# Expert passes regrouped: six passes of three experts in place of three passes of four

## What was changed

```diff
@@ def pass_plan():
     wide = [[(i, 96), (56 + i, 32)] for i in range(8)]
-    middle = [[(r, 64), (r + 1, 64)] for r in range(8, 44, 2)]
-    light = [[(r + j, 32) for j in range(4)] for r in range(44, 56, 4)]
+    middle = [[(r, 64), (r + 1, 64)] for r in range(8, 38, 2)]
+    light = [[(38 + j, 64), (44 + j, 32), (50 + j, 32)] for j in range(6)]
     plain = wide + middle
-    for at, four in zip((0, 11, 22), light):
-        plain.insert(at, four)
+    for at, three in zip((2, 6, 11, 15, 20, 24), light):
+        plain.insert(at, three)
     return plain
@@ the pass loop of TensorE
-                        for x, f in enumerate(fills):
-                            if x >= 2:
-                                pe.wait_ge(S[("fill_act", "fill_dve")[f % 2]], (filled(q + 1, f - 2) + 1) // 2)
-                            fill(q + 1, f)
+                        def fill_some(part):
+
+                            for x, f in part:
+                                if x >= 2:
+                                    pe.wait_ge(S[("fill_act", "fill_dve")[f % 2]], (filled(q + 1, f - 2) + 1) // 2)
+                                fill(q + 1, f)
+
+                        turns = list(enumerate(fills))
+                        fill_some(turns[:3])
+                        if p and not fills:
+                            combine(p - 1)
                         pe.wait_ge(S["hh_full"], l * NP + p + 1)
                         for f in range(2):
                             last = pe.transpose(W0[:, f * P:(f + 1) * P], hh[:, f:FF:2], ident)
                         if last_of(p):
                             last = slot_weights(q + 1)
                         last.then_inc(S["tr_full"], 1)
-                        if p:
+                        if p and fills:
                             combine(p - 1)
+                        fill_some(turns[3:])
                         pe.wait_ge(S["hT_full"], hT_at(p) + 1)
```

## What the kernel has to compute

```python
def one_block(args):
    tok, w, e = args
    xb = x_pad[tok]
    hb = jax.nn.silu(xb @ wg[e]) * (xb @ wu[e])
    return (hb @ wd[e]) * w[:, None]
...
def moe(h, router_w, router_b, wg, wu, wd, swg, swu, swd):
    ...
    routed = routed_experts(x, eidx, w.astype(x.dtype), wg, wu, wd)
    shared = (jax.nn.silu(x @ swg) * (x @ swu)) @ swd
    return (routed + shared).reshape(B, S, D)
```

## The kernel as it stood

| | before |
|---|---|
| median of 3 runs | 1595.33 us (1592.98 to 1602.84) |
| profiled execution, its own time | 1602.87 us |
| its span | 1600.8 us |
| PE busy | 1483.1 us (93%) |
| PEld, DVE, ACT busy | 757.5, 413.9, 387.2 us |
| mean granted clock of TensorE | 0.962 |
| DMA | 509.57 MB, mean 318 GB/s |
| gate and up matmuls, L1822 | 422.9 us |
| down matmuls, L1853 | 211.6 us |
| gather, L1763 | 148.6 us |
| 297.30 to 481.50 us (layer 0, passes 0 to 10) | PE busy 182.95 of 184.20 us, DMA 403 GB/s |
| 530.00 to 672.50 us (layer 0, later passes) | PE busy 142.50 of 142.50 us, DMA 414 GB/s |

### One profiled run, no edit

The page is one execution under the profiler, slowest core; times in us unless marked ns, Lnnn a source line. Parts: engine busy times, 40 slices in busy tenths (PEclk is TensorE's granted clock), DMA queues, the critical chain, the costliest instruction groups (busy, mean ns, idle before and its releaser), DMA issues.

```text
span 1600.8 us, 20538 instructions
## 1 busy us (share of the span) xinstructions
PE 1483.1 (93%) x8192; PEld 757.5 (47%) x8192; DVE 413.9 (26%) x978; ACT 387.2 (24%) x1077; POOL 49.3 (3%) x86
## 2 busy tenths in 40 slices
PE   5997998899998899999899989989999999999895
PEld 2444665454453445444345445554444444544433
DVE  2116515121221212211253233432121112211113
ACT  2114404122221112121244212412222211212112
POOL 0000301000000000000100000100000000000000
PEclk9998899999999999999889998999999999999997
DMA  9977514899998999999942243188999999998971
GB/s 396 365 282 290 181 63 164 343 417 421 420 419 322 421 421 418 381 398 421 393 158 105 106 161 115 60 336 342 421 421 420 388 377 421 420 421 343 423 323 33
DMA packets 65888, 509.57 MB, mean 318 GB/s; under 512 B 7776, under 2 KB 8048, under 8 KB 10208
## 3 DMA queue, kind: packets, MB, share of 16 engines
q1 hardware_dynamic: 62064, 490.17, 74.9%
q0 software_dynamic: 3728, 18.07, 3.1%
HBM read 499.16 MB, written 11.01 MB: 319 GB/s over the span
## 4 chain that ended last, share of the span: by engine, by line
PE 80%; DMA 9%; ACT 3%; DVE 3%; issue 2%; SPq 1%; PEld 1%; PEldq 1%; ACTq 0%; DVEq 0%
PE bank L1822 24%; PE banks L1853 11%; DMA s_gu_ring<-in_moe_wu_dram 9%; PE banks L1763 7%; PE banks L426 5%; PE banks L1023 3%; PE ybank L1785 3%; PE banks L1785 3%; PE bank L1788 3%; PE banks L646 3%; PE bank L480 2%; PE banks L1051 2%; PE bank L492 1%; PE bank L1773 1%; PE banks L1028 1%
## 5 line engine op out<-in xcount | busy, mean ns | idle before, releaser
L1822 PE MATMUL bank<-s_gu_ring,s_hbuf 128*32 128x512 f32 (+1 forms) x2560 | 422.9, 613 | 31.6 <-DMA s_gu_ring<-in_moe_wu_dram 31.6
L1822 PEld LDWEIGHTS bank<-s_gu_ring,s_hbuf 128*32 128x32 f32 (+1 forms) x2560 | 134.9, 125 | 310.4 <-issue 310.4
L1853 PE MATMUL banks<-s_dn_ring,s_hTs 128*32 128x512 f32 (+1 forms) x1280 | 211.6, 597 | 2.4 <-ACT s_hTs L1899 2.4
L1951 DVE TENSOR_TENSOR s_ylo<-banks,s_yhi 128x512 fp32r<-128x512 f32 x116 | 80.3, 692 | 338.8 <-ACT s_yhi L1907 338.8
L1763 PE MATMUL banks<-s_sel,s_htok 128*128 128x512 f32 (+2 forms) x640 | 148.6, 381 | 0.5 <-issue 0.5
L1763 PEld LDWEIGHTS banks<-s_sel,s_htok 128*128 128x128 f32 x640 | 110.0, 188 | 61.6 <-issue 45.0
L1907 ACT CAST s_yhi<-banks 128x512 fp32r<-128x512 f32 x116 | 68.0, 586 | 282.0 <-PE banks L1853 282.0
L1946 DVE SCALAR_TENSOR_TENSOR s_hh<-s_sg,s_wsl,bank 128x256 f32<-128x256 f32 x58 | 27.9, 480 | 371.2 <-ACT s_sg L1891 371.2
L1891 ACT ACTIVATE s_sg<-bank 128x256 f32<-128x256 f32 x58 | 22.3, 385 | 410.5 <-PE bank L1822 410.5
L1853 PEld LDWEIGHTS banks<-s_dn_ring,s_hTs 128*32 128x32 f32 (+1 forms) x1280 | 58.8, 122 | 123.7 <-issue 120.9
L1933 DVE COPY s_hbuf<-banks 128x512 f32<-128x512 f32 (+1 forms) x60 | 40.4, 674 | 110.1 <-PE banks L1763 110.1
(11 more groups left out here) (414 smaller groups left out, 1518.0 us busy)
## 6 DMA issues: line engine op xcount, KB each, us to landing
s_gu_ring<-in_moe_wg_dram SPq DMA_DIRECT2D x128, 1024.0 KB, 13.5
s_gu_ring<-in_moe_wu_dram SPq DMA_DIRECT2D x128, 1024.0 KB, 15.6
s_dn_ring<-in_moe_wd_dram SPq DMA_DIRECT2D x128, 1024.0 KB, 14.8
s_gu_ring<-in_ada_w_dram SPq DMA_DIRECT2D x24, 2048.0 KB, 11.9
s_gu_ring<-in_win_dram SPq DMA_DIRECT2D x6, 2048.0 KB, 12.3
s_gu_ring<-in_wqkv_dram SPq DMA_DIRECT2D x3, 2048.0 KB, 20.1
s_gu_ring<-in_wo_dram SPq DMA_DIRECT2D x2, 2048.0 KB, 7.9
s_gu_ring<-in_shared_up_dram SPq DMA_DIRECT2D x2, 2048.0 KB, 13.4
```

Of the source, the lines that this page charges most:

```text
L1822: last = pe.matmul(W0[o:o + n, :], tokens_of(p, k)[:, o:o + n], w[:, k, :, :], start=(k == 0), stop=(k == KC - 1))
L1853: last = pe.matmul((W1, W2)[half][o:o + n, :], hTs[:, f, o:o + n], dn_ring[:, dn_of[(l, r)][0], w0:w0 + 512], start=(f == 0), stop=(f == 1))
L1951: dve.tensor_tensor(ylo[:, half, :], (W1, W2)[half], yhi[:, half, :].bitcast(F32), ALU.subtract).then_inc(S["y_low"], 1)
```

## Timing with the edit

Run time went up by 8.2%.

The kernel after takes 1727.15 us (median of 4 runs, 1725.4 to 1729.94) against 1594.15 us of the kernel before in the same comparison: a ratio of 1.0816, 95% interval 1.078 to 1.0853, 133 us slower. The profiled execution of after took 1729.94 us, with a span of 1728.0 us.

What follows compares the result with a forecast made beforehand. The prediction took TensorE to bound the expert stage. From 1595 us it added 167 for mixed widths and took off 38 for removed waits and slow matmuls, giving 1724, lowered to 1715 us for overlap; range 1640 to 1755.

Steps and rivals of the forecast that it cites:

- The main cause: New expert passes: 64-wide and 32-wide column tiles do not run side by side; 13.9 us more a pass.
- The step from one change of width in the trace of before: Expert projections: a late weight load at 448.24 and 0.15 us extra were read as two widths not running side by side.
- The split: Each new pass: 8 + 4 steps taking two turns add 10.3 us; 24 width changes of 0.15 us add 3.6.
- The term: Mixed widths in the new expert passes: 13.9 us more a pass, 167 us over twelve passes.
- The gain: Expert weight stream: nearly all 31.6 us of gate-and-up weight waits removed, perhaps 8 us of slow matmuls too; about 38 us.
- The sums ahead of the transposes: Expert passes: they cover 6.0 us of waits for hh but leave the copy behind the transposes uncovered; counted as zero.
- The step that failed: Whole kernel, final step: the changes may overlap a little, so 1724 us was lowered to 1715.
- The sum: Whole kernel: 1595 + 167 - 38 = 1724 us, before any allowance for overlap.

## Afterwards

### Why the prediction was right, and where its terms were off

**The main cause, as predicted.** The change makes the kernel 133 us slower because its twelve new passes mix a 64-wide with two 32-wide column tiles, and TensorE does not run a 64-wide tile beside 32-wide ones: the gate and up projection of such a pass takes 15.88 us in place of 6.87, the down projection 7.92 in place of 3.57. With the same plan and the same loads but the 64-slot expert cut into two 32-wide tiles, the passes took 6.87 and 3.57 us and the kernel 0.9925 of before; with mixed widths put into sixteen passes of the kernel before, and nothing else, it took 211 us more (one run). These two show the cause from both sides.

**The step from one change of width in the trace of before.** The prediction read a weight load that waited for the matmuls of another width to end, took it to mean that two widths take turns, and put a new pass at 13.9 us more: 12 steps of 0.86 us and 24 changes of 0.15. Measured: 13.4 us. It called this the one place where the width changes. There are five in each layer of before; the other four come right behind waits for expert weights, and in the second layer the same place shows the same 7.02 us (at 1229.44 us). The reading was right all the same, though it stood on one load. The split held too: with each width in one block a gate and up projection took 14.00 us, so the second turn is worth about 7 us and a change 0.13. The term was 167 us and came to 160. The Trainium skill (TensorEngine Tiling (Array Packing), Key Properties) says that changing the tiling mode drains the engine, and that different tiles can load and multiply in parallel. The trace agrees with the first, by the loads that wait 0.81 to 0.84 us; with the second it agrees for four tiles of 32 or two of 64 (6.87 us for eight steps), and for 64 beside 32 the measurement decides: 15.88 us.

**The gain.** The prediction took off 31.6 us of waits for weights and about 8 us of slow matmuls behind them, 38 us in all. The waits fell to 1.1 us. The matmuls at L1822 and L1861 grew by 151.8 us and not by 160, which leaves 8 us for the slow ones that went; with the same plan and the 64-slot expert cut into two 32-wide tiles, these two groups took 8.9 us less than in before (625.6 against 634.5). So the gain was there in the rows. But the prediction gave all of it to the plan, and took loss and gain as independent of each other. They are not: a slow new pass gives the transfers of expert weights time to run ahead. Busy times of after, a new pass (343.12 to 372.43 us) and the wide pass behind it: stretch, us, then busy us of PE, PEld, DVE, ACT and POOL, TensorE's granted clock, DMA share and GB/s.

```profile
343.12:372.43 29.31, 29.31 (x104) 8.51 (x108) 5.14 (x15) 4.00 (x13) 0.00 (x0) 1.00 0.55 216
372.43:388.37 15.94, 15.94 (x122) 7.29 (x116) 2.90 (x5) 4.00 (x13) 0.00 (x0) 1.00 0.93 370
```

The matmuls of the slow pass run at the full granted clock, and DMA is busy for a 0.55 share only. In 343.1 to 372.4 us the queue of transfers waited for places in both rings:

```profile
SPq L1453 <- PE bank L1822: 12.7, 1, 12.7
SPq L1457 <- PE banks L1861: 12.4, 1, 12.4
```

The rings are full and the stream idles. Where the same plan ran without mixed widths, so that passes took 16 us again, 16.2 us of waits were back in ten places, nearly all at passes of three experts. The even spread of loads thus removed about half of the 31.6 us of waits; the rest was hidden by the loss itself. In time, that kernel was 12 us faster than before (ratio 0.9925, interval 7 to 17 us), where the prediction had taken off 38.

**The sums ahead of the transposes** were counted as zero. Alone, with the passes of before, they changed the time by a ratio of 0.9977 (0.9952 to 1.0002); the 6.0 us of waits for hh, the gated result, were traded for waits for the copy behind the transposes, and the gather moved behind the transposes left 1.9 us.

**The step that failed** is the last one. The sum was 1724 us, 3 us from the measured 1727; the prediction then went to 1715 because the changes "may overlap a little". No row showed that. Overlap would have meant a load of one width issued during the turn of the other, and in the rows of after each load waits out that turn (0.81 to 0.84 us). That the sum itself came within 3 us is in part luck: the loss was put 7 us too high (167 for 160), and by the measured times the gain was 160 - 133 = 27 us where 38 were taken off. Part of what was missing there: the first projection of a layer still waits, no longer for weights but for 2.0 us that the profile puts down to nothing (4.0 us in two layers).

**How the spans add up.** The spans of the two profiled executions differ by 127 us: 160 of turns, less 30.5 of waits for weights, 8 of slow matmuls and 6.0 of waits for hh, plus 2.8 for the copy, 1.9 for the gather and 4.0 ahead of the first projection, makes 124. Another 7.5 us lie ahead of the first expert pass: the shared expert's down matmuls start at 287.06 us in after and at 279.53 in before. The change touches nothing there; the granted clock was 0.53 in the mean from 20 to 44 us of after, and 0.91 from 20 to 38 us of before. Together the rows overshoot the 127 us by 5 us, which stay open.

### What to carry to other kernels

Where several experts share TensorE's columns, give all tiles of a step the same width, if need be by cutting a wide one: four tiles of 32 took 6.87 us where 64 + 32 + 32 took 15.88. Before a packing is costed by its columns, look in the trace for a place where the width changes; one late weight load told the price of 160 us here. And price a fix of the weight stream by what stays when nothing else got slower: of the 30 us of waits that went, 15 came back when the loss was taken away.

### What the runs showed of the hardware

The separation of the widths is complete in these runs. The 64-wide tile occupies half of the columns and the two 32-wide tiles the other half, and still each width has a turn of its own of 0.86 us a step, and each change costs 0.13 us more, whether the widths alternate (15.88 us for a gate and up projection) or come in blocks (14.00 us, with 14 changes fewer). The time does not follow the number of matmuls: a projection of 48 records took 15.88 us and one of 64 records over the same columns took 6.87. And inside a block of one width a load, here of tokens, runs ahead of its matmul in the same columns, one every 0.43 us; at the change of width it waited 0.81 us.
